# ScalarE copies the late modulation rows in two steps, and six products change place in TensorE's order

### Which function is being tuned?

```python
h = rmsnorm(x, norm1) * (1 + scale1) + shift1
q_a, kv_a, k_r, u = split(h @ w_in)
q = rmsnorm(q_a, q_norm) @ w_qb                  # 8 heads
ckv, k_rope = rmsnorm(kv_a, kv_norm), rotate(k_r)
attn = softmax(q @ keys * ATTN_SCALE) @ values    # latent tokens read 1024 + 128 keys
pooled = pool_mix(u, w_pool, pool_scale)
x = x + gate1 * (concat(attn, pooled) @ w_o)
h2 = rmsnorm(x, norm2) * (1 + scale2) + shift2
x = x + gate2 * (square(relu(h2 @ w1)) @ w2)      # then one last rmsnorm
```

### What does the change do?

For sections 2 and 3 ScalarE copies both halves of the rows, the lower as soon as it is full (`rows_lo`) and the upper in a step of its own (`rows_act`); VectorE's copy of the upper half is gone there. Section 2's lower columns go ahead of `top_t`, where five filler products (`warm`) stood and are dropped. Section 3's lower columns go from score half 12 to 9, and the mix from 13 to 15. Ahead of the attention, the root spread `wide` comes after a key tile instead of before it, the squares of tiles 5 to 8 and the own rows' scaling `h` are reordered, the last key tile is done in four parts in place of two halves, one pool product is done in two parts around `q_wide`, and `qc_mm` 1 goes ahead of `turn_mm` 2.

```diff
...
-          ("kv", 4), ("stat", 3), ("roots", (0, 4)), ("sq", 4), ("kv", 5), ("wide", 0), ("sq", 5), ("kv", 6), ("stat", 4), ("h", 0), ("kv", 7), ("stat", 5), ("sq", 6),
-          ("rows", (1, 0)), ("rows", (1, 1)), ("stat", 6), ("sq", 7), ("rows", (1, 2)), ("rows", (1, 3)), ("rows_lo", 1), ("sq", 8), ("rows", (1, 4)), ("rows", (1, 5)), ("stat", 7),
-          ("kv_half", (8, 0)), ("cols_a", 1), ("rows", (1, 6)), ("rows", (1, 7)), ("rows_hi", 1), ("stat", 8), ("roots", (4, 9)), ("kv_half", (8, 1)), ("cols", 1), ("shift", 0), ("q_a", (0, 0)),
+          ("kv", 4), ("stat", 3), ("roots", (0, 4)), ("sq", 4), ("kv", 5), ("sq", 5), ("stat", 4), ("kv", 6), ("wide", 0), ("sq", 6), ("stat", 5), ("kv", 7), ("h", 0),
+          ("rows", (1, 0)), ("rows", (1, 1)), ("rows", (1, 2)), ("rows", (1, 3)), ("rows_lo", 1), ("stat", 6), ("sq", 7), ("sq", 8), ("rows", (1, 4)), ("rows", (1, 5)), ("stat", 7),
+          ("kv_part", (8, 0)), ("cols_a", 1), ("rows", (1, 6)), ("rows", (1, 7)), ("rows_hi", 1), ("stat", 8), ("roots", (4, 9)), ("kv_part", (8, 1)), ("kv_part", (8, 2)), ("cols", 1),
+          ("kv_part", (8, 3)), ("shift", 0), ("q_a", (0, 0)),
...
-          ("unit", 0), ("q_sum", 0), ("q_pow", 0), ("kv_pow", 1), ("kv_pow", 2), ("rope_g", 2), ("turn_mm", 0), ("q_diag", 0), ("turn", 0), ("u", (0, 1)), ("unit", 1), ("q_wide", 0),
-          ("qb_mm", 0), ("unit", 2), ("nope", 0), ("u_out", 0), ("turn_mm", 1), ("turn", 1), ("qb_mm", 1), ("qc_mm", 0), ("qc_hi", 0), ("q_b", 0), ("turn_mm", 2), ("qc_mm", 1), ("turn", 2),
+          ("unit", 0), ("q_sum", 0), ("q_pow", 0), ("kv_pow", 1), ("kv_pow", 2), ("rope_g", 2), ("turn_mm", 0), ("q_diag", 0), ("turn", 0), ("u_part", (0, 1, 0)), ("unit", 1), ("q_wide", 0), ("u_part", (0, 1, 1)),
+          ("qb_mm", 0), ("unit", 2), ("nope", 0), ("u_out", 0), ("turn_mm", 1), ("turn", 1), ("qb_mm", 1), ("qc_mm", 0), ("qc_hi", 0), ("q_b", 0), ("qc_mm", 1), ("turn_mm", 2), ("turn", 2),
...
-BESIDE = {1: [("ctx", 0), ("rows_out", 2)], 2: [("cols_a", 2), ("cols", 2)], 11: [("rows_out", 3)], 12: [("cols_a", 3), ("cols", 3)], 13: [("mix", 0), ("mix", 1)]}
+BESIDE_TOP[6] += [("rows_lo", 2)]
+BESIDE = {1: [("ctx", 0), ("rows_act", 2)], 2: [("cols", 2)], 8: [("rows_lo", 3)], 9: [("cols_a", 3)], 11: [("rows_act", 3)], 12: [("cols", 3)], 15: [("mix", 0), ("mix", 1)]}
...
-STEPS += [("top_c", 0), ("top_t", 0), ("rows", (2, 6)), ("rows", (2, 7))]
+STEPS += [("top_c", 0), ("cols_a", 2), ("top_t", 0), ("rows", (2, 6)), ("rows", (2, 7))]
...
+            def rows_act(s):
+                act.wait_ge(ring_used, DC * (s + 1))
+                act.wait_ge(cols_filled, 2 * s)
+                nc.scalar.activation(mod_rows[:, 512:D], bank[1], ACT.Copy).then_inc(rows_b, 1)
...
-            def kv_half(at):
-                i, half = at
+            def kv_part(at):
+                i, part = at
                 t = TILES[i]
-                if half == 0:
+                if part == 0:
                     pe.wait_ge(x_in[t], 16)
-                for c in range(4 * half, 4 * half + 4):
+                for c in range(2 * part, 2 * part + 2):
                     op = mm(kv_out(i), x[:, t, c, :], wg_kv[:, kind_of(t), c, :], start=c == 0, stop=c == DC - 1, skip_group_check=True)
-                if half:
+                if part == 3:
                     op.then_inc(kv_filled, 1)
...
-                warm(5, 4)
...
```

More of the change, by code:

```diff
@@ L585, in _ @@
             nc.scalar.activation(es[:, :], cols[:, C_C:C_C + 2 * DC], ACT.Exp, scale=-1.0).then_inc(silu_exp, 1)
-            work = {"silu": silu_out, "rows_lo": rows_out, "rows_out": rows_out, "wg_ctx": wg_ctx_half, "h": own_h, "shift": shift, "sq": sq_tile, "norm": norm, "turn": turn, "q_sq": q_squares, "nope": nope, "q_b": q_b,
+            work = {"silu": silu_out, "rows_lo": rows_out, "rows_act": rows_act, "wg_ctx": wg_ctx_half, "h": own_h, "shift": shift, "sq": sq_tile, "norm": norm, "turn": turn, "q_sq": q_squares, "nope": nope, "q_b": q_b,
                     "qc_hi": absorb, "lat": lat, "mix": mix, "ctx": ctx_keys, "last": last}
@@ L902, in _ @@
             nc.vector.tensor_reduce(pick[:, :], ident[:, :].rearrange("p (g r) -> p r g", g=4)[:, 0:4, :], AX_X, ALU.add).then_inc(pick_set, 1)
-            work = {"rows_hi": rows_out, "rows_out": rows_out, "rope": rope, "shift_out": shift_out, "cols": mod_cols, "gain_a": gain_a, "wg_a": wg_a, "gained": gained, "sq": sq_tile, "roots": roots, "wide": wide, "h": own_h, "norm": norm, "unit": unit,
+            work = {"rows_hi": rows_out, "rope": rope, "shift_out": shift_out, "cols": mod_cols, "gain_a": gain_a, "wg_a": wg_a, "gained": gained, "sq": sq_tile, "roots": roots, "wide": wide, "h": own_h, "norm": norm, "unit": unit,
                     "turn": turn, "q_sum": q_sum, "q_diag": q_diag, "q_wide": q_wide, "q_b": q_b, "absorb": absorb, "u_out": pool_evac,
@@ L1235, in values @@
                 op.then_inc(v_filled, 1)
-            work = {"warm": warm, "rows": rows, "silu": silu_turn, "cols_a": cols_a, "cols": mod_cols, "shift": shift, "shift_out": shift_out, "kv": kv_tile, "kv_half": kv_half, "stat": stat, "wide": wide, "turn_mm": turn, "q_a": q_a, "q_sum": q_sum,
+            work = {"warm": warm, "rows": rows, "silu": silu_turn, "cols_a": cols_a, "cols": mod_cols, "shift": shift, "shift_out": shift_out, "kv": kv_tile, "kv_part": kv_part, "stat": stat, "wide": wide, "turn_mm": turn, "q_a": q_a, "q_sum": q_sum,
                     "q_wide": q_wide, "qb_mm": q_b, "qc_mm": absorb, "u": pool_in, "u_part": pool_part, "top": tops, "top_c": top_ctx, "top_t": top_rows, "lat": lat,
```

### What does the profiler show before the change?

One profiled execution on the slowest core, in us unless ns is written; L12 is line 12 of the kernel. 1 busy time (PEld: TensorE's weight loads), 2 busy tenths in 40 slices (PEclk: granted clock), 3 DMA queues, 4 the chain that ended last, 5 costly groups with the idle time before them and its releaser, 6 DMA issues.

```text
span 309.2 us, 5376 instructions; the slowest of 8 cores (306.2 to 309.2 us)
## 1 busy us (share of the span) xinstructions
PE 284.7 (92%) x2152; PEld 249.1 (81%) x2152; DVE 137.8 (45%) x332; ACT 70.2 (23%) x192; POOL 28.8 (9%) x64
## 2 busy tenths in 40 slices
PE   0689998998999999959999999999999999999992
PEld 0159995897866744546799999999999999999992
DVE  3025485386877239994153342423423414411152
ACT  1108233163400322204302021111111111111143
POOL 1000010173490000001002100000000000000000
PEclk9999999999999999978999999999999999999997
DMA  4999999999458787697072599999999999999202
GB/s 120 311 317 338 334 333 295 290 301 317 174 138 256 187 237 209 210 289 246 8 204 73 142 306 324 336 322 317 315 296 322 310 314 305 316 304 320 85 1 76
DMA packets 24273, 76.51 MB, mean 247 GB/s; under 512 B 3112, under 2 KB 6456, under 8 KB 23992
## 3 DMA queue, kind: packets, MB, share of 16 engines
q1 hardware_dynamic: 23960, 75.87, 79.7%
q10 hardware_dynamic: 288, 0.30, 0.3%
HBM read 75.47 MB, written 0.68 MB: 246 GB/s over the span
## 4 chain that ended last, share of the span: by engine, by line
issue 46%; PE 32%; DMA 8%; DVE 7%; ACT 3%; SPq 2%; POOL 1%; POOLq 0%; DVEq 0%; ACTq 0%
DMA x_then_p<-in_x 6%; PE bank L1021 4%; PE bank L1185 3%; DVE w_qu_then_tokens L710 3%; PE bank L1254 3%; PE bank L1244 3%; PE bank L962 3%; DMA ring<-in_w_gate 2%; PE bank L1158 2%; PE bank L983 2%; PE bank L1069 2%; SPq L297 1%; PE bank L1159 1%; PE bank L1177 1%; PE bank L1135 1%
## 5 line engine op out<-in xcount | busy, mean ns | idle before, releaser
L1276 PE MATMUL bank<-w_qu_then_tokens,ring 128*128 128x146 f32 x512 | 69.2, 287 | 0.0
L1276 PEld LDWEIGHTS bank<-w_qu_then_tokens,ring 128*128 128x128 f32 x512 | 65.8, 189 | 0.0
L1244 PE MATMUL bank<-wg_kv_then_sums,ring 128*128 128x144 f32 x480 | 63.7, 286 | 0.0
L1244 PEld LDWEIGHTS bank<-wg_kv_then_sums,ring 128*128 128x128 f32 x480 | 60.8, 190 | 0.1
L925 DVE TENSOR_TENSOR q_sq_then_scaled<-bank,rope_q_then_root 128x146 f32<-128x146 f32 x32 | 9.8, 309 | 80.2 <-PE bank L1276 72.6
L597 ACT ACTIVATE sq_then_relu<-q_sq_then_scaled 128x128 f32<-128x128 f32 x64 | 19.1, 346 | 103.4 <-DVE q_sq_then_scaled L925 103.4
L962 PE MATMUL bank<-ring,silu 128*32 128x256 f32 x256 | 22.5, 449 | 10.3 <-DMA ring<-in_w_ada 10.3
L962 PEld LDWEIGHTS bank<-ring,silu 128*32 128x32 f32 x256 | 6.2, 116 | 22.9 <-issue 14.9
L562 ACT ACTIVATE x_then_p<-bank 128x512 f32<-128x512 f32 x18 | 10.8, 600 | 51.3 <-PE bank L1180 51.2
L1021 PE MATMUL bank<-wg_kv_then_sums,x_then_p 128*128 128x160 f32 x128 | 21.2, 326 | 0.6 <-DMA x_then_p<-in_x 0.6
L1021 PEld LDWEIGHTS bank<-wg_kv_then_sums,x_then_p 128*128 128x128 f32 x128 | 19.9, 210 | 0.6 <-issue 0.6
(11 more groups left out here) (180 smaller groups left out, 336.8 us busy)
## 6 DMA issues: line engine op xcount, KB each, us to landing
ring<-in_w SPq DMA_DIRECT2D x64, 512.0 KB, 7.1
ring<-in_w_ada SPq DMA_DIRECT2D x32, 512.0 KB, 11.8
ring<-in_w_gate SPq DMA_DIRECT2D x16, 512.0 KB, 5.9
x_then_p<-in_x SPq DMA_DIRECT2D x9, 512.0 KB, 18.1
ring<-in_w_o SPq DMA_DIRECT2D x8, 512.0 KB, 9.9
w_qu_then_tokens<-in_w_u SPq DMA_DIRECT2D x2, 1024.0 KB, 18.5
w_qu_then_tokens<-in_w_q SPq DMA_DIRECT2D x1, 1024.0 KB, 20.9
w_qb_then_gain<-in_w_qb SPq DMA_DIRECT2D x1, 1024.0 KB, 8.2
```

Source lines behind the costliest of these rows:

```text
L1244: op = mm(acc(i, d), w[:, d * P:(d + 1) * P], moving, start=first and any(held[0] == d for _, held in ACC[i]), stop=False, skip_group_chec ...
L1276: op = mm(bank[HIDDEN[f % 4]][:, 0:NS], w[:, c * P:(c + 1) * P], h2[:, c, :], start=c == 0, stop=c == DC - 1)
```

### What were the times without the change?

| | before |
|---|---|
| median of 3 runs | 310.05 us (309.38 to 324.99) |
| profiled execution's own time | 310.99 us |
| its span on the slowest core | 309.2 us |
| TensorE busy | 284.7 us (92%) |
| VectorE busy | 137.8 us (45%) |
| ScalarE busy | 70.2 us (23%) |
| 130 to 140 us: TensorE, VectorE, ScalarE busy | 6.66, 9.76, 1.18 us |
| 130 to 140 us: granted TensorE clock | 0.73 |
| 190 to 270 us: TensorE busy, DMA share | 80.00 us, 1.01 then 0.99 |

### What happened to the run time?

The edit saved 0.73% of the run time.

| | before | after |
|---|---|---|
| median | 310.66 us | 308.39 us (306.67 to 310.15) |
| ratio to the kernel before | 1 | 0.9927, 95% interval 0.9911 to 0.9943 |
| profiled execution's own time | 310.99 us | 309.79 us |
| its span on the slowest core | 309.2 us | 308.0 us |
| spans of the eight cores | 306.2 to 309.2 us | 301.4 to 308.0 us |

The change is faster, by 0.73%, about 2.3 us.

A forecast was written before the change was run, and what follows sets the result against it. TensorE was taken to bound the kernel where the change acts. Savings of 6.8 + 0.85 + 0.8 = 8.4 us, all ahead of the MLP, gave a forecast of 301.7 us, range 299.0 to 304.8.

The forecast's parts named there:

- the small term: Ahead of the attention: TensorE's 1.03 us wait for the seventh tile's squares should mostly go; counted as 0.8 us gained.
- The large terms: Late sections: 6.8 us from section 3's pause and half clock, 0.85 us from section 2's lower columns filling a wait.
- the large term: Section 3's late columns: ScalarE's earlier copy of the upper rows removes TensorE's 3.35 us pause and half clock; 6.8 us.
- The rival named for the other side: Mix waits for VectorE's mod, and the MLP's weight stream eats the rest; about 306 us left, no chance of its own.
- Its other half: MLP: its weight stream, full from 190 to 270 us, keeps its old pace and eats the rest; no separate size or chance.
- The steps that were counted as nothing: Split key tile, pool product and root spreads: only swap waits under 0.9 us where VectorE's and ScalarE's chain bounds; 0 us.

### Why was the prediction wrong?

The prediction was 301.7 us, in a range of 299.0 to 304.8 us; the kernel took 308.39 us. The direction came out, the size did not: 8.4 us were forecast and 2.3 us measured.

**Main cause.** The new order of the squares ahead of the attention takes back some 4.4 us of the gain of about 7 us that the change of the late sections brings. In it ScalarE squares the eighth key tile behind its copy of section 1's lower rows, and the own rows' scaling ahead of both comes later. TensorE runs out of work at the product that sums that tile's squares and waits 1.93 us on all cores but one (1.35 us there), and behind that wait it goes at half clock, some 3 us long on five cores, 10 us on two and over 13 us on one, the slowest. With only the two lines of the order put back that hold these squares, the root spread, the own rows' scaling and section 1's first rows, the kernel took 304.06 us, ratio 0.9784 in place of 0.9927; the difference, 1.43% of 310.66 us, is the 4.4 us. One square is enough: with the late sections changed alone (the late part) the ratio was 0.9774, and with the eighth tile's square then moved behind that copy it was 1.0091.

**The step that failed** is the small term: the wait of 1.03 us for the seventh tile's squares "should mostly go, as those squares now come ahead of the own rows' scaling. I count 0.8." That wait did go. But the step followed one tile and not the next: what was put ahead on ScalarE put something else behind, and TensorE, rid of one wait, arrived earlier at the next. The term was counted as +0.8 us of gain and is a loss of about 4.4 us. That step alone is 5.2 of the 6.7 us by which the prediction was off.

**The large terms held.** 6.8 us were counted for TensorE's pause at section 3's columns with the half clock behind it, and 0.85 us for section 2's lower columns that fill a wait, 7.65 us together; with the late part alone the kernel took 304.24 us against 311.13 us, 6.9 us. On core 0 the stretch from the first score half to the output projection went from 50.47 to 42.90 us, and on core 6 from 48.08 to 42.87 us: how much there is to save hangs on how long that core had paused, 3.35 and 2.41 us, and gone at half clock behind it.

**What the large term was put down to** was a little over half of it. The prediction credited ScalarE's copy of the upper rows. With that copy alone, all else in its old place, the kernel took 307.52 us, 1.25% under the kernel before, where the late part as a whole took it 2.26% under. The stretch from the first score half to the output projection was then 45.83 us in place of 42.88, and 1.73 us of that is the mix waiting for VectorE's mod. The mix two score halves later hides that: in the change the mod is done at 140.59 us and the mix starts at 142.34 us. The rival named for the other side, a wait at the mix, was thus real and was met by the change. Its other half, a weight stream of the MLP that keeps its old pace and eats the gain, did not come: from the output projection to the end the cores took 158.3 to 159.5 us before and 158.6 to 159.2 us after.

**The steps that were counted as nothing** were nothing: with the tile in parts, the split pool product and the swapped products the kernel took 304.06 us, without them 304.24 us (ratios 0.9784 and 0.9774). From the first key turn to the first head's maximum core 0 takes 17.71 us before and 17.70 us after, though `qc_mm` 1 now waits 1.24 us where `turn_mm` 2 had waited 0.48 and the first maximum 0.56 us.

**Why half clock and not only a wait.** The profile of the kernel before already showed the price of a pause: after 3.35 us without work the late columns ran at half clock, 1.87 us for 0.95. The prediction used that for the place where a pause goes and did not ask where one might come. In the change the windows show a granted clock of 0.50 from 52 to 60 us on three cores and 0.79 on four others. The Trainium skill, page "TensorE: Matmul & The Clock Gate", section "What's actually happening", says that a gate ahead of the array passes half of the clock's pulses or all of them, by how busy the engine has lately been. On the two levels the trace agrees: its stretches that lie wholly in such a spell read 0.50, 1.2 of 2.4 GHz. What makes the gate close was not settled by any run here.

**Why the slowest core matters here.** The metric is the slowest of eight. In the change's profile cores 0, 1 and 3 end at 303.4 to 303.6 us, near the 302.3 us of the slowest core with the late part alone; core 7, whose clock was down longest, ends at 308.0 us and sets the time. A spell whose length differs from core to core costs what the unluckiest core pays.

**What stays open.** That the clock falls behind this order of products was shown; what in it makes the fall was not. With two key tile parts put into the wait it was 0.65 us or less, under the 1.03 us that no fall followed in the other order, and the clock still fell on five of eight cores (306.15 us).

### What carries over to other kernels?

When a step is moved ahead on one engine, list what it pushes back on that engine and follow each of those to the product that waits for it; a wait that vanishes moves its engine earlier to the next one. On TensorE price a new wait with the half clock that may follow, on the core where it lasts longest, since the slowest core is the time. Time two rearrangements of one change apart: here one was worth 2.26% and the other cost 1.23%, and together they looked like a small gain.

### What did the runs show of the hardware that was not expected?

- The same wait does not bring the same clock. With the eighth tile's square moved back by one step, four cores waited 2.38 us at the same place; two went on at half clock and two at full clock, and they ended at 307.0 and 307.8 us against 302.6 and 303.5 us. So it was in the kernel before: six cores waited 2.41 us at the late columns, and two came back at half clock (1.87 us for the turns) and four at full clock (1.05 us), to fall a little later; their granted clock from 130 to 140 us was 0.66 and 0.83.
- No fall followed a wait of 1.03 us between rows' products on any core of the kernel before, nor of the three experiments that keep its order of the squares, 32 core traces; one followed a wait of 0.57 to 0.65 us, with a sum and column turns of two columns for another 1.4 us behind it, on five of eight. None followed a wait of 1.73 us between score halves and the mix on eight cores.
- The spell's length varies more than the wait: behind the same 1.93 us the granted clock was 0.50 from 53 to 56 us and full from 56 us on one core, and 0.50 from 51 to 64 us on another.
